# Four moves in the order of steps of a one-layer hybrid encoder kernel

**Profiler page.** One profiled execution on the slowest core, in us unless ns is written; L12 is line 12 of the kernel. 1 busy time (PEld: TensorE's weight loads), 2 busy tenths in 40 slices (PEclk: granted clock), 3 DMA queues, 4 the chain that ended last, 5 costly groups with the idle time before them and its releaser, 6 DMA issues. The chain is left out here.

```text
span 913.8 us, 12998 instructions
## 1 busy us (share of the span) xinstructions
PE 864.6 (95%) x5185; PEld 774.6 (85%) x5185; DVE 608.9 (67%) x827; ACT 488.3 (53%) x634; POOL 56.4 (6%) x118
## 2 busy tenths in 40 slices
PE   5989999989999998999999998999999999999994
PEld 5988989979988987999999997788777877887882
DVE  4565467763344256687655556768878988898875
ACT  5555466654423234453333343877677667677753
POOL 3302011120011011000000000000000000000000
PEclk9999999989999999999999999999999999999998
DMA  8846443324466857844446552149999999999961
GB/s 260 236 149 230 121 135 104 104 77 135 138 85 111 151 92 142 183 139 152 140 135 230 165 195 103 47 173 344 354 334 354 340 346 332 351 340 348 346 224 61
DMA packets 99236, 182.94 MB, mean 200 GB/s; under 512 B 5369, under 2 KB 71169, under 8 KB 99169
## 3 DMA queue, kind: packets, MB, share of 16 engines
q1 hardware_dynamic: 95264, 171.47, 59.5%
q0 software_dynamic: 3104, 8.39, 3.6%
q10 hardware_dynamic: 800, 2.18, 0.9%
HBM read 176.18 MB, written 5.82 MB: 199 GB/s over the span
## 5 line engine op out<-in xcount | busy, mean ns | idle before, releaser
L1331 DVE TENSOR_TENSOR unit_r<-arena,unit_r 128x2048 fp32r<-128x2048 f32 x63 | 144.5, 2293 | 173.1 <-ACT unit_r L961 173.1
L1340 DVE TENSOR_TENSOR w_r<-arena,w_r 128x2048 fp32r<-128x2048 f32 x96 | 218.8, 2288 | 41.1 <-ACT w_r L972 40.7
L566 PE MATMUL pj<-xn_r,unit_r 128*128 128x320 f32 x1536 | 235.3, 311 | 1.9 <-issue 1.6
L566 PEld LDWEIGHTS pj<-xn_r,unit_r 128*128 128x128 f32 x1536 | 225.6, 188 | 8.0 <-issue 5.5
L972 ACT ACTIVATE w_r<-arena 128x2048 fp32r<-128x2048 f32 x96 | 183.6, 1916 | 39.9 <-DMA arena<-in_w_exp_up 19.9
L863 PE MATMUL pj<-w_r,xg 128*128 128x512 f32 x768 | 191.0, 398 | 0.0
L863 PEld LDWEIGHTS pj<-w_r,xg 128*128 128x128 f32 x768 | 141.9, 189 | 30.6
L961 ACT ACTIVATE unit_r<-arena 128x2048 fp32r<-128x2048 f32 x63 | 120.3, 1909 | 36.3 <-DMA arena<-in_w_in 11.6
L885 PE MATMUL pj<-w_r,hidT 128*128 128x512 f32 x384 | 93.2, 391 | 3.5 <-DVE hidT L1695 1.9
L885 PEld LDWEIGHTS pj<-w_r,hidT 128*128 128x128 f32 x384 | 71.5, 188 | 20.9 <-DVE w_r L1340 4.5
L566 PE MATMUL pj<-br_r,unit_r 128*128 128x320 f32 x384 | 59.8, 311 | 1.7 <-issue 1.5
(11 more groups left out here) (356 smaller groups left out, 839.8 us busy)
## 6 DMA issues: line engine op xcount, KB each, us to landing
arena<-in_w_in SPq DMA_DIRECT2D x40, 1024.0 KB, 5.4
arena<-in_w_exp_gate SPq DMA_DIRECT2D x64, 512.0 KB, 4.5
arena<-in_w_exp_up SPq DMA_DIRECT2D x64, 512.0 KB, 5.9
arena<-in_w_exp_down SPq DMA_DIRECT2D x64, 512.0 KB, 5.1
arena<-in_w_mem_k SPq DMA_DIRECT2D x4, 1024.0 KB, 7.1
arena<-in_w_mem_v SPq DMA_DIRECT2D x4, 1024.0 KB, 7.2
arena<-in_w_br_mem SPq DMA_DIRECT2D x4, 1024.0 KB, 5.0
arena<-in_w_br_mlstm SPq DMA_DIRECT2D x4, 1024.0 KB, 4.9
```

The lines of the kernel that those rows point to most:

```text
L566: last = mm(bank_of(s)[0:out_rows, 0:out_cols], l, r, start=k == 0, stop=k == len(pairs) - 1)
L1331: v.tensor_tensor(unit_r[n % RING][:, 1, :], ringw[:, n % RING, :], unit_r[n % RING][:, 0, :], ALU.subtract).then_inc(u_lo, 1)
L1340: v.tensor_tensor(w_r[u % NS][:, 1, :], raw_w[u % NS], w_r[u % NS][:, 0, :], ALU.subtract).then_inc(m_lo, 1)
```

**Timings so far.**

- profiled execution: 915.64 us
- span of the profile: 913.8 us
- PE matmul busy: 864.6 us, 95%
- weight load into PE busy: 774.6 us, 85%
- DVE busy: 608.9 us, 67%
- ACT busy: 488.3 us, 53%
- POOL busy: 56.4 us, 6%
- mean granted PE clock: 0.987 of full speed

**Computes.**

```python
xn = rmsnorm(x); z = xn @ w_in
qk_raw, v_raw, o_raw, i_raw, f_raw, u_raw, gv_raw, mq_raw, gate_raw = split_in_proj(z)
qk = silu(causal_conv(qk_raw, conv_buf, w, b))           # 4 taps over the tokens
lf = log_sigmoid(f_raw + f_b)                            # gate logarithm, scanned over the tokens
h, (C1, n1, m1) = mlstm_sequence(q, k, v, ig, lf, (C0, n0, m0))
sc = einsum('blhd,bmhd->bhlm', mq, mem_k) * 256**-0.5    # attention into 256 memory tokens
att = einsum('bhlm,bmhd->blhd', softmax(sc), mem_v)
x = x + (sum_b sigmoid(gate_b) * (branch_b @ w_br_b)) @ w_out
x = x + hier_moe(rmsnorm(x))                             # 32 experts, top 2 inside the top group of 4
y = rmsnorm_final(x)
```

**Patch.** The two functions of the gate logarithm become a step of their own, `gates_log`, one `memv` tile later on ACT. In the attention stage the event of a `qk` step comes first, then the convolution, then the scaling of the probabilities (a step `probs` of its own), then the split of the unit (`unit_split`), for all odd c. POOL's `pair_gv` goes from `heads_done` to behind the output transfers of the third head (h = 2). In `res`, `hnT` goes from j = 0 to j = 1, `logits` from j = 1 to j = 2. PE's order changes only by the last of these.

```diff
-             xT(0), xT(1), xT(2), lambda: None, lambda: step("gates"), x_rest(0), x_rest(1), x_rest(2),
+             xT(0), xT(1), xT(2), lambda: None, lambda: step("gates"), lambda: (step("gates_log", ring=None, eng=None), x_rest(0)()), x_rest(1), x_rest(2),
...
             f, h = events.pop(0)
             f(h)
+            if c:
+                step("conv", c - 1, ring=None, eng=None)
+            if f is sc:
+                step("probs", h, 0, ring=None, eng=None)
+                step("probs", h, 1, ring=None, eng=None)
+            if c % 2:
+                step("unit_split", n, ring=None, eng=None)
...
-            if u and j < 2:
+            if u and j >= 1:
                 for c in (2 * u - 2, 2 * u - 1):
-                    if j == 0:
+                    if j == 1:
                         step("hnT", c, ring="hx", eng="AD"[c % 2])
                     else:
                         step("logits", c, ring=None, eng=None)
...
-                elif kind == "gates":
+                elif kind == "gates_log":
                     act.wait_ge(s_g1, 1)
...
                     v.tensor_reduce(nmx[0:n, h, i0:i0 + w], ...).then_inc(s_nmx, 1)
-
+                elif kind == "probs":
+                    h, which = a
...
                     dve.wait_ge(*done("sc", h, which))
...
-                elif kind == "qk" and a[0] >= 1:
-                    conv(a[0] - 1)
+                elif kind == "conv":
+                    conv(a[0])
...
-                if s["ring"] == "pj" and s["last"] and s["unit"] + RING < len(UNITS) and not behind_event(kind, a):
+                if kind == "unit_split":
+                    unit_second_part(a[0] + RING)
+                elif s["ring"] == "pj" and kind != "qk" and s["last"] and s["unit"] + RING < len(UNITS):
                     unit_second_part(s["unit"] + RING)
...
-                elif kind == "heads_done":
-                    pool.wait_ge(*done("num", 3, 2))
-                    pair_samples(pair_gv, xn_r)
...
                     if seq == 1 and h < 2:
                         load_state(h + 2)
+                    elif seq == 1 and h == 2:
+                        pool.wait_ge(*done("kt", 2, 1))
+                        pool.wait_ge(*done("ss", 2))
+                        pair_samples(pair_gv, xn_r)
```

More of the change, by code:

```diff
@@ L207 @@
         _s["evacuated"] = _seen[_s["ring"], _s["eng"]]
[L209 to L222, removed]
 _last_use = {_s["unit"]: _s["at"] for _s in STEPS if _s["ring"] == "pj"}
@@ L990, in _ @@
                 mine = s["ring"] and s["eng"] == "A"
-                if unit_due(kind, a) is not None:
-                    unit_first_part(unit_due(kind, a))
                 if mine:
@@ L1193, in _ @@
                     af(expo.rearrange("p a b -> p (a b)"), expo.rearrange("p a b -> p (a b)"), ACT.Exp).then_inc(s_lge, 1)
-                if s["ring"] == "pj" and s["last"] and s["unit"] + RING < len(UNITS) and not behind_event(kind, a):
+                if kind == "unit_split":
+                    unit_first_part(a[0] + RING)
+                elif s["ring"] == "pj" and kind != "qk" and s["last"] and s["unit"] + RING < len(UNITS):
                     unit_first_part(s["unit"] + RING)
@@ L1358, in _ @@
                 mine = s["ring"] and s["eng"] == "D"
-                if unit_due(kind, a) is not None:
-                    unit_second_part(unit_due(kind, a))
                 if (mine and kind != "router") or kind == "sc":
@@ L1446, in _ @@
                     v.tensor_reduce(nmx[0:n, h, i0:i0 + w], b[0:n, 0:w * 256].rearrange("p (a m) -> p a m", m=256), axis=AX.X, op=ALU.max, negate=True).then_inc(s_nmx, 1)
+                elif kind == "probs":
+                    h, which = a
+                    n, w = (128, 2) if which == 0 else (64, 1)
+                    i0 = 0 if which == 0 else 2
                     dve.wait_ge(*done("sc", h, which))
```

**Outcome.** Change in run time: -0.58%.

The changed kernel takes 901.78 us (median of 17 runs, 895.35 to 907.83), the kernel before 907.42 us (17 runs beside them, 901.99 to 911.62). The ratio is 0.9942, interval 0.9923 to 0.9960: 5.3 us less, between 3.6 and 7.0. The two profiled executions differ by twice as much: 915.64 and 904.63, spans of 913.8 and 902.9.

The account below looks back on a forecast made before the run. PE, nearly always busy, was taken as the bound, each gap costing its length plus half-clock time. Terms -4.0 - 7.0 - 0.3 + 2.9 = -8.4 us from 910.92 gave 902.5 us, 8-in-10 range 897 to 906.5.

Parts of the forecast that it names:

- Gate logarithm: At the memory values: PE's 2.65 us wait for a split and its half clock go; -4.0 us, bounds 0 to 4.0.
- Attention events first: Ahead of the last `av`: the 3.99 us gap and its half clock go; -7.0 us, bounds 3.5 to 7.0.
- Sample pairing: Wait on `pair_gv` goes, but PE then waits 3.5 us at first `u`, its load landing unmoved; -0.3 us.
- rival 2: First `u` load lands with its issue: PE waits 0.5 at most, pairing brings 4.7, total 898.1 us; chance 0.10.
- Residual transposes: In `res`: `hnT` copy waits behind an expert split, PE stands at `logits`, half clock follows; loss of 2.9 us.
- rival 1: The gap at `logits` brings no half clock: that part is +0.4, total 900.0 us; chance 0.15.
- rival 3: Attention: only the convolution swap ahead of the last copies counts, gain 3.5, total 906.0 us; chance 0.13.
- rival 4: Convolutions starve the attention stage, 11.1 us more over three heads, total 920.6 us; chance 0.04.
- rival 5: Each gap is filled by the next late engine, only the gate part stays; total 909.8 us; chance 0.08.

Follow-up runs that it names:

- experiment 1: The kernel before, run and profiled once more unchanged; ratio to before 1.0003 (0.9977 to 1.0029).
- experiment 2: The changed kernel with the gate logarithm back in its old place; ratio to the kernel before 0.9945 (0.9920 to 0.9970).
- experiment 3: The changed kernel with the attention stage back in its old order; ratio to the kernel before 1.0009 (0.9981 to 1.0036).
- experiment 8: The changed kernel with the n outputs kept aside by a POOL copy and written in the `res` stage; ratio to the kernel before 0.9851.
- experiment 6: The changed kernel with `hnT` back at j = 0 and `logits` at j = 1; ratio to the kernel before 0.9925 (0.9895 to 0.9956).
- experiment 12: The changed kernel with n outputs written in `res` and `hnT` at j = 0, `logits` kept at j = 2; 890.21 us, ratio to before 0.9798.
- experiment 5: The changed kernel, run and profiled once more unchanged; ratio to the kernel before 0.9936 (0.9908 to 0.9963).
- experiment 10: The changed kernel with both gmlp norm broadcasts on SP's queue behind the first `u` load; ratio to the kernel before 0.9891.

**Why the prediction was right or wrong.**

**Gate logarithm: mis-sized.** Predicted -4.0, measured -0.3. The edit does what was said: ACT splits at 51.69 (51.3 predicted) and the stall is gone. The step that failed is "I take 4.0, since ACT's row at 55.20 shows no wait for a transfer". The wait lay one link further up: ACT's row at 46.54 waited 3.28 us for the weights, DVE's remainder and gate logic follow it, and Exp follows them. With the load 2.6 us faster the gap is 0.29 us (experiment 1), with the split 2.0 us earlier 0.66 (experiment 2), and neither brings a half clock. The bounds, 0 to 4.0, held the value; the choice between them did not. What the new order buys is cover for the executions with a late load.

**Attention events first: right.** Predicted -7.0, measured -6.1. No gap, full clock behind it. The copies came even earlier than the 188.8 of the prediction: 181.77 with the 4.6 us that the kernel led by at the fourth head's scores (172.42 and 167.83) is 186.4. Most of this arose at the row maximum, which came 4.0 us earlier (178.34 and 169.75, less 4.6) and not the 1.8 of one convolution: it now waits for the scores and not for DVE's own work in front of it. The half clock is the uncertain part: six microseconds at 0.50 in the earlier trace rows, a mean of 0.72 over six in experiment 3.

**Sample pairing: right, and for the reason given.** Predicted -0.3, measured -0.1. The wait went to `u`, 3.63 us long (3.5 predicted), on a transfer that landed at 373.0; with the lead of 13.3 us up to the fourth head that is 386.3, against 386.4 held fixed. That the wait came out so close is partly luck: it was 1.52 us in the second profile of the same kernel, and 1.5 to 5.5 over seven. The cause can be said more narrowly than "the state outputs block both": of these outputs it is the n values. The spacing of 11 us was read as the second load waiting behind the first. Experiment 8 shows the packets of the loads slowed by a factor of six while the n outputs are under way; without them the load lands in 5.1 us. Waiting behind the first is not enough: in the changed kernel the second landed 12.2 us behind it (360.8 and 373.0). So rival 2 is wrong for this kernel, and true as soon as the n outputs are out of the way.

The Trainium skill warns of such a transfer in "DMA: Bandwidth & Descriptors", section "Rules for kernel authors": a strided last dimension becomes one descriptor for each element. The runs agree that it is dear, but its price fell on the packets of another queue, 0.31 against 0.052 us, of which that section says nothing.

**Residual transposes: the loss and its place right, its size open.** Predicted +2.9; experiment 6 gives +1.0 to +1.5, unresolved. The split in front of the copy, the wait at both `logits`, the end of the copy (548.2 with a lead of 12.4 is 560.6; 560.7 predicted) and the clock of 0.50 came as described, and rival 1 is out. The term was uncertain on the other side: the old order's gap of 1.48 us also brings a half clock in some executions (experiment 6), so less is lost than against the one profile of before. By the start of the same matmul the stage itself lost 2.2 us between the first two profiles (lead 12.4 ahead of it, 10.2 behind it) and 1.7 between the second two (14.0 and 12.3), so the forecast was too high there. But a term was missing, the half clock near 596, which took another 1.5 us of the lead between the first two profiles and none between the second two, which both have it.

**Sum.** -0.3 - 6.1 - 0.1 + 1.0 to 1.5 is -5.0 to -5.5, and the direct comparison gives -5.3. With each part known to about 3 us this shows no contradiction, and not more. The forecast of -8.4 lies outside the interval of 3.6 to 7.0 less. The gate term put the gain 3.7 us too high, the attention stage 0.9 and the pairing 0.2; the residual transposes, forecast 1.4 to 1.9 too dear, hid part of that, and 3.1 is left. That 902.5 us is close to the measured 901.78 owes to chance: the median of before came out 3.5 us lower with more runs, which is about what the gain was over-estimated by. Rivals 3, 4 and 5 did not happen: no wait ahead of the last `av`, and none ahead of `qk` tiles.

**What to carry to other kernels.**

Before a stall is priced from one profile, follow it up link by link until a row waits for a transfer or for nothing; if it ends at a transfer, the price may be that execution's, and a second profile of the same kernel is the cheapest test. A load that lands late whenever it is issued is a sign to look at what else is on the DMA engines, small outputs above all, before an order of steps is changed. Moving a consumer out of the way of a stall gains nothing while the cause of the stall still holds the next one.

**What the runs showed that was not expected.**

Two outputs of 1 KB, in 4-byte pieces, made the 1 KB packets of the weight loads take 0.31 us instead of 0.052 over eight microseconds (experiment 8); three stalls of this kernel (the pairing, the first `u` unit, and the `w_out` load in experiment 12) have them beside the slow load. A fourth seems to go with them: in all ten profiles with the n outputs behind the heads PE waits 0.5 to 3.4 us between 266 and 279 us, put down to `issue`, and in the four without them it has none over 0.1 us there. Why is not shown.

The length of a gap does not tell whether the clock falls. It fell behind 1.48 us in experiment 6 and not behind the same 1.48 us in before. Waits of 2.25 and 1.52 us left it at 1.00 in experiment 5, and one of 2.08 us in experiment 10 did not. Near 596 in the changed kernel it was at 0.50 with PE busy all the time. The same products ran at full clock in the first profile of before, and at half clock in its second (window, columns as in the earlier trace rows):
```profile
605.00:609.00 4.00, 4.00 (x13) 3.09 (x12) 2.01 (x2) 1.28 (x1) 0.00 (x0) 0.58 0.34 131
```
All eight profiles with a wait of 3.4 to 3.5 us at the first `logits` show this late half clock, and one of the six others does. Whether that wait brings it is not shown.
